# Moving the halo addition and the pool mixer's norm apply from VectorE to GpSimd in a two-layer decoder trunk

### What is the reference?

```python
def rms_norm(x, g):
    return x * lax.rsqrt(jnp.mean(x * x, axis=-1, keepdims=True) + 1e-6) * g

def pool_mixer(h, w, b, scale):          # 4 channel groups of 256, windows 2, 4, 8, 16
    csum = jnp.cumsum(h, axis=1)
    for gi, win in enumerate((2, 4, 8, 16)):
        c = csum[..., group gi]
        lo = jnp.pad(c, ((0, 0), (win, 0), (0, 0)))[:, :S]
        p[gi] = (c - lo) / count - h[..., group gi]
    return (jnp.einsum('bsgc,gcd->bsgd', p, w) + b) * scale

def conv_glu_ffn(h, w_in, conv_w, conv_b, w_out):   # d_ff 2816, causal depthwise conv, width 3
    a, g = split(causal_conv(h @ w_in, conv_w) + conv_b)
    return (a * silu(g)) @ w_out

for i in (0, 1):
    h = h + mixer[i](rms_norm(h, norm_mix[i]))      # 0: pooling, 1: attention, window 128
    h = h + conv_glu_ffn(rms_norm(h, norm_ffn[i]))
return rms_norm(h, norm_f)
```

### What was edited?

The halo addition of the conv (two columns of two chunks) becomes a step `ha` of GpSimd's list, and silu waits for it there. The whole of `x1` goes to GpSimd as a plain product of two tensors; the norm's vector is multiplied into the rows of the pool weights once at the start, on VectorE. The weights are loaded in float32 through the sync queue into two conv buffers. ScalarE's first step waits for these eight scalings. Of the pool mixer's four channel pairs, only the first keeps its sums within the in-projections.

```diff
-    at = (12, 13, 14, 15, 16, 17, 18, 19, 19, 20, 20, 21) if late else (1, 3, 5, 6, 8, 10, 12, 13, 15, 17, 19, 20)
-    for s, step in zip(at, small):
-        put(dve, s, step)
-    put(dve, 22, ("x1", m, 3), ("x1", m, 2), ("x2", m, 3), ("x2", m, 2), ("hp", m, 7), ("hp", m, 6))
-    put(dve, 23, ("x3", m, 3), ("x3", m, 2), ("x1", m, 1), ("x1", m, 0), ("hp", m, 5), ("hp", m, 4))
-    put(dve, 24, ("x3", m, 1), ("x3", m, 0), ("hp", m, 3), ("hp", m, 2))
+    for i, (a, b) in enumerate(((7, 6), (5, 4), (3, 2), (1, 0))):
+        at = (12, 20, 22, 23)[i]
+        put(pool, at, ("x1", m, a), ("x1", m, b))
+        at = (14, 21, 22, 23)[i]
+        if i < 3:
+            put(dve, at, ("x2", m, a), ("x2", m, b))
+        put(dve, at, ("x3", m, a), ("x3", m, b))
+    put(dve, 23, ("hp", m, 7), ("hp", m, 6))
+    put(dve, 24, ("hp", m, 5), ("hp", m, 4), ("hp", m, 3), ("hp", m, 2))
     put(dve, 25, ("hp", m, 1), ("hp", m, 0))
...
             out["dve"] += dve.get(s - 0.5, []) + [("tp", t, jj)] + dve.get(s, [])
+            out["pool"].append(("ha", t, jj))
             if jj % 2 == 1 and t < N - 1:
                 out["pool"].append(("hc", t, jj // 2))
...
+            off = W_OFF["pool"][0]
+            for k in range(2):
+                q.dma_start(out=acc[k][:, :, :], in_=wall_d[:, off + 1024 * k:off + 1024 * k + 1024].rearrange(
+                    "p (k t) -> p k t", k=2)).then_inc(d_pw, 16)
...
-            a.wait_ge(v_set, 8)
+            a.wait_ge(v_set, 16)
...
                 elif what == "si":
-                    a.wait_ge(v_cv, count["tp", n, s[2]])
+                    a.wait_ge(g_ha, count["ha", n, s[2]])
...
+            v.wait_ge(d_pw, 32)
+            for g in range(4):
+                for kc in range(2):
+                    o = g * 512 + kc * 256
+                    v.tensor_scalar(out=poolw[:, o:o + 256], in0=acc[g // 2][:, g % 2, kc * 256:kc * 256 + 256],
+                                    scalar1=pc(P_G + 2 * g + kc), scalar2=None, op0=ALU.mult).then_inc(v_set, 1)
...
-                    if n > 0:
-                        v.wait_ge(g_hc, count["hc", n - 1, jj // 2])
-                    v.wait_ge(v_rd, 2 * k + 2)
-                    v.tensor_tensor(out=buf[:, :, 0:2], in0=buf[:, :, 0:2], in1=hal[:, 2 * jj:2 * jj + 2, :],
-                                    op=ALU.add).then_inc(v_cv, 1)
...
-                elif what == "x1":
...
-                    x_op(v.tensor_copy(xn[c % 2][:, 0:16], halo[:, c, :]))
-                    m = v.scalar_tensor_tensor(out=xn[c % 2][:, 16:528], in0=hb(n)[:, c, :], scalar=pc(P_G + c),
-                                               in1=rst[0][:, :], op0=ALU.mult, op1=ALU.mult)
...
-                    x_op(v.tensor_copy(halo[:, c, :], xn[c % 2][:, 512:528]))
...
+                elif what == "ha":
+                    jj = s[2]
+                    k = count["tp", n, jj] - 1
+                    g.wait_ge(v_rd, 2 * k + 2)
+                    if n > 0:
+                        g.wait_ge(g_hc, count["hc", n - 1, jj // 2])
+                    buf = acc[k % NACC]
+                    g.tensor_tensor(out=buf[:, :, 0:2], in0=buf[:, :, 0:2], in1=hal[:, 2 * jj:2 * jj + 2, :],
+                                    op=ALU.add).then_inc(g_ha, 1)
...
+                elif what == "x1":
+                    c = s[2]
+                    if c == 7:
+                        g.wait_ge(a_rs[0], count["rs", n, 0])
+                        g.wait_ge(d_h[n % NH], 16 * (n // NH + 1))
+                    if count[s] > 2:
+                        g.wait_ge(v_pl, count[s] - 2)
+                        g.wait_ge(g_xh, count[s] - 2)
...
+                    g.tensor_copy(xn[c % 2][:, 0:16], halo[:, c, :]).then_inc(g_xs, 1)
+                    g.tensor_tensor(out=xn[c % 2][:, 16:528], in0=hb(n)[:, c, :], in1=rst[0][:, :], op=ALU.mult).then_inc(g_x1, 1)
+                    g.wait_ge(g_x1, count[s])
+                    g.wait_ge(g_xs, count[s])
+                    g.tensor_copy(halo[:, c, :], xn[c % 2][:, 512:528]).then_inc(g_xh, 1)
```

More of the change, by code:

```diff
@@ L61, in put @@
         where.setdefault(slot, []).extend(steps)
-    small = []
-    for a, b in ((7, 6), (5, 4)):
-        small += [("x1", m, a), ("x1", m, b), ("x2", m, a), ("x2", m, b), ("x3", m, a), ("x3", m, b)]
     if late:
@@ L269, in build @@
     for e, names in (("act", ("id", "si", "sq", "rs", "pe", "ek", "eq", "x")),
-                     ("dve", ("tp", "fo", "x1", "x2", "x3", "hp", "ev", "b", "rc", "tc", "eo", "ho")),
-                     ("pool", ("mu", "hc", "nr"))):
+                     ("dve", ("tp", "fo", "x2", "x3", "hp", "ev", "b", "rc", "tc", "eo", "ho")),
+                     ("pool", ("mu", "hc", "nr", "ha", "x1"))):
         for name in names:
@@ L405, in build @@
         a_rs = [sem(f"a_rs{i}") for i in range(2)]
-        v_set, v_t1, v_rd, v_cy, v_cv, v_fo, v_ap, v_x = (sem(n) for n in (
-            "v_set", "v_t1", "v_rd", "v_cy", "v_cv", "v_fo", "v_ap", "v_x"))
+        v_set, v_t1, v_rd, v_cy, v_cv, v_fo, v_ap = (sem(n) for n in (
+            "v_set", "v_t1", "v_rd", "v_cy", "v_cv", "v_fo", "v_ap"))
         v_nm = [sem(f"v_nm{i}") for i in range(2)]
@@ L410, in build @@
             "v_pl", "v_hp", "v_ev", "v_b", "v_rc", "v_tc", "v_eo", "v_ho"))
-        g_set, g_mu, g_hc, g_h1, g_nr = (sem(n) for n in ("g_set", "g_mu", "g_hc", "g_h1", "g_nr"))
+        g_ha, g_x1, g_xs, g_xh, g_set, g_mu, g_hc, g_h1, g_nr = (sem(n) for n in ("g_ha", "g_x1", "g_xs", "g_xh", "g_set", "g_mu", "g_hc", "g_h1", "g_nr"))
         g_ss = [sem(f"g_ss{i}") for i in range(2)]
@@ L614, in tensor_program @@
                     if n == 0 and c == 7:
-                        pe.wait_ge(d_pw, 16)
+                        pe.wait_ge(v_set, 16)
                     for kc in range(2):
@@ L769, in scalar_program @@
                     if n == NT:
-                        a.wait_ge(v_x, count["x3", n - 1, 0])
+                        a.wait_ge(v_pl, count["x3", n - 1, 0])
                     a.activation(out=kT[n % 2][:, gp, 128:640], in_=bank(key), func=AF.Identity, bias=pc(P_BK + gp)).then_inc(a_ek, 1)
@@ L813, in rst_free @@
             if pi == 0 and prev < NT:
-                a.wait_ge(v_x, count["x1", prev, 0])
+                a.wait_ge(g_x1, count["x1", prev, 0])
             else:
@@ L875, in vector_program @@
                     v.tensor_tensor(out=hb(n)[:, d, :], in0=bank(key), in1=hb(n)[:, d, :], op=ALU.add).then_inc(v_fo, 1)
-                elif what == "x1":
[L877 to L883, removed]
-                    x_op(v.tensor_copy(xn[c % 2][:, 0:16], halo[:, c, :]))
-                    m = v.scalar_tensor_tensor(out=xn[c % 2][:, 16:528], in0=hb(n)[:, c, :], scalar=pc(P_G + c),
-                                               in1=rst[0][:, :], op0=ALU.mult, op1=ALU.mult)
-                    m.then_inc(v_x, 1)
-                    v.wait_ge(v_x, count[s])
-                    after(small[0])
-                    x_op(v.tensor_copy(halo[:, c, :], xn[c % 2][:, 512:528]))
                 elif what == "x2":
@@ L893, in vector_program @@
                     w = 2 ** (c // 2 + 1)
+                    v.wait_ge(g_x1, count["x1", n, c])
                     after(small[0])
+                    if count[s] > 2:
+                        v.wait_ge(v_pl, count["x1", n, c] - 2)
                     x_op(v.tensor_tensor_scan(out=win[c % 2][:, :], data0=xn[c % 2][:, 16:528], data1=xn[c % 2][:, 16 - w:528 - w],
@@ L1021, in cast_piece @@
                 g.dma_start(out=wslot[i % NSLOT][:, 0:ncols], in_=wall_d[:, off:off + ncols]).then_inc(d_wc[i % NSLOT], 16)
-            off, ncols = W_OFF["pool"]
             g.memset(halo[:, :, :], 0.0).then_inc(g_set, 1)
-            g.dma_start(out=poolw[:, :], in_=wall_d[:, off:off + ncols]).then_inc(d_pw, 16)
             for i in range(NSLOT):
@@ L1052, in gpsimd_program @@
                     w1 = P_CW + (l * 3 + 1) * 44 + 4 * j
-                    g.wait_ge(v_cv, k)
+                    g.wait_ge(g_ha, k)
                     if n == NT - 1:
@@ L1070, in gpsimd_program @@
                                     in1=rec[:, u % 4, :].unsqueeze(2).to_broadcast([128, 4, 256]), op=ALU.mult).then_inc(g_nr, 1)
+                elif what == "x1":
[3 more added lines that the diff above has]
+                        g.wait_ge(d_h[n % NH], 16 * (n // NH + 1))
+                    if count[s] > 2:
+                        g.wait_ge(v_pl, count[s] - 2)
+                        g.wait_ge(g_xh, count[s] - 2)
+                    if count[s] > 8:
+                        g.wait_ge(g_xh, count[s] - 8)
+                    g.tensor_copy(xn[c % 2][:, 0:16], halo[:, c, :]).then_inc(g_xs, 1)
[3 more added lines that the diff above has]
+                    g.tensor_copy(halo[:, c, :], xn[c % 2][:, 512:528]).then_inc(g_xh, 1)
                 elif what == "ss":
```

### Where does the old version spend its time?

One profiled execution on the slowest core, in us unless ns is written; L12 is line 12 of the kernel. 1 busy time (PEld: TensorE's weight loads), 2 busy tenths in 40 slices (PEclk: granted clock), 3 DMA queues, 4 the chain that ended last, 5 costly groups with the idle time before them and its releaser, 6 DMA issues.

```text
span 2886.6 us, 43737 instructions; the slowest of 8 cores (2873.7 to 2886.6 us)
## 1 busy us (share of the span) xinstructions
PE 2389.2 (83%) x11582; PEld 1073.5 (37%) x11812; DVE 2026.5 (70%) x4404; ACT 1523.7 (53%) x2801; POOL 1166.0 (40%) x1284
## 2 busy tenths in 40 slices
PE   1199987969787889789888798898898898898997
PEld 0044433424243334334334344343343343343433
DVE  3779559676768686865956957947848758669584
ACT  2355244444444454754845836827737647547452
POOL 2445234343425251451542633623624624525432
PEclk9999998989899999999999999999999998999999
DMA  9045687888877644334334334335235244243352
GB/s 245 3 103 124 149 233 140 204 166 202 173 191 173 180 140 162 142 97 163 138 99 154 130 118 163 106 111 190 85 128 176 80 161 143 90 142 124 129 162 97
DMA packets 64176, 412.37 MB, mean 143 GB/s; under 512 B 7104, under 2 KB 7232, under 8 KB 31296
## 3 DMA queue, kind: packets, MB, share of 16 engines
q1 hardware_dynamic: 57456, 369.19, 39.4%
q0 software_dynamic: 6480, 40.37, 10.2%
HBM read 399.05 MB, written 73.40 MB: 164 GB/s over the span
## 4 chain that ended last, share of the span: by engine, by line
PE 48%; DVE 19%; issue 16%; ACT 7%; DMA 5%; POOL 3%; DVEq 1%; ACTq 0%; POOLq 0%; SPq 0%
PE ps L591 20%; PE ps L601 18%; DVE acc L864 4%; PE ps L629 4%; PE ps L693 4%; DVE acc L858 3%; DMA h<-x 2%; DVE region L968 2%; ACT acc L727 2%; ACT region L788 2%; DMA wslot<-wbf 2%; DVE hn L938 2%; ACT L710 1%; POOL act L1037 1%; DVE region L895 1%
## 5 line engine op out<-in xcount | busy, mean ns | idle before, releaser
L591 PE MATMUL ps<-hn,wslot 128*128 128x512 bf16 x5493 | 1303.3, 392 | 228.0 <-DVE acc L864 185.3
L591 PEld LDWEIGHTS ps<-hn,wslot 128*128 128x128 bf16 x5632 | 553.8, 100 | 935.2 <-issue 355.7
L727 ACT ACTIVATE acc<-ps,par_s 128x512 f32<-128x512 f32 x704 | 522.6, 768 | 345.9 <-PE ps L591 344.2
L1037 POOL TENSOR_TENSOR act<-acc 128x512 bf16<-128x512 f32 x330 | 423.2, 1295 | 576.6 <-ACT acc L733 576.3
L601 PE MATMUL ps<-act,wslot 128*128 128x512 bf16 x2607 | 602.8, 387 | 53.0 <-POOL act L1037 48.1
L858 DVE SCALAR_TENSOR_TENSOR acc<-ps,par_s,acc 128x511 f32<-128x511 f32 x704 | 498.1, 741 | 147.5 <-ACT acc L727 145.8
L748 ACT ACTIVATE sq<-h 128x512 bf16<-128x512 f32 x320 | 198.5, 626 | 596.1 <-DVE h L875 273.1
L864 DVE SCALAR_TENSOR_TENSOR acc<-ps,par_s,acc 128x510 f32<-128x510 f32 x704 | 490.2, 736 | 0.0
L601 PEld LDWEIGHTS ps<-act,wslot 128*128 128x128 bf16 x2640 | 261.7, 99 | 381.5 <-issue 88.3
L875 DVE TENSOR_TENSOR h<-ps,h 128x512 f32<-128x512 f32 x128 | 88.3, 690 | 356.5 <-PE ps L601 356.5
L1092 POOL TENSOR_TENSOR sacc<-sacc,sq 128x512 f32<-128x512 f32 x200 | 239.0, 1195 | 243.3 <-ACT sq L748 237.6
(11 more groups left out here) (65 smaller groups left out, 1577.8 us busy)
## 6 DMA issues: line engine op xcount, KB each, us to landing
wslot<-wbf SPq DMA_DIRECT2D x186, 1024.0 KB, 5.8
wslot<-wbf SPq DMA_DIRECT2D x112, 704.0 KB, 4.2
h<-x SPq DMA_DIRECT2D x8, 2048.0 KB, 22.6
mid<-h SPq DMA_DIRECT2D x32, 512.0 KB, 7.1
h<-mid SPq DMA_DIRECT2D x8, 2048.0 KB, 9.4
out<-h SPq DMA_DIRECT2D x16, 1024.0 KB, 8.5
wbf<-wall POOLq DMA_DIRECT2D x15, 1024.0 KB, 14.1
wslot<-wall POOLq DMA_DIRECT2D x11, 1024.0 KB, 9.0
```

The source lines that it names most:

```text
L591: m = pe.matmul(bank(s + (ag,)), w[:, kc * 512 + sub * 128:kc * 512 + sub * 128 + 128], hn_of(n)[:, kc, :], start=(kc == 0), stop=(kc == K ...
L727: a.activation(out=acc[k % NACC][:, ag, :], in_=bank(key), func=AF.Identity, bias=pc(cb), scale=pc(w2)).then_inc(a_id, 1)
L1037: g.tensor_tensor(out=act_of(n)[:, jj, :], in0=acc[k % NACC][:, 0, :], in1=acc[k % NACC][:, 1, :], op=ALU.mult).then_inc(g_mu, 1)
```

### How fast was the old version?

| | |
|---|---|
| median of 3 runs | 2913.2 us (2885.25 to 3079.58) |
| profiled execution, its own time | 2887.66 us |
| its span (slowest core) | 2886.6 us |
| busy: TensorE | 2389.2 us, 83% |
| busy: VectorE | 2026.5 us, 70% |
| busy: ScalarE | 1523.7 us, 53% |
| busy: GpSimd | 1166.0 us, 40% |
| spans of the eight cores | 2873.7 to 2886.6 us |
| mean granted TensorE clock of the cores | 0.953 to 0.961 |

### Did it help?

The edit cost 1.4% of the run time.

The changed kernel is slower: it takes 1.0137 times as long as the kernel before (95% interval 1.0093 to 1.018). The profiled execution took 2922.64 us with a span of 2921.6 us, against 2887.66 us and 2886.6 us. The median of all four runs, 3014.95 us, takes in two that ran with a lower TensorE clock on four cores and isn't used; the ratios here leave such runs out.

What follows compares the result with a forecast made beforehand. The prediction took TensorE to set the time, often waiting in the in-projections for VectorE's last conv tap. Its terms, attention, pool in-projections and out-projections, summed as 2888 - 45 - 50 + 60 = 2853 us, range 2805 to 2915 us.

Steps and rivals of the forecast that it cites:

- The out-projections: Six pool passes: bank free some 8 us later, last product 1 to 2 us later; about 10 us a pass, 60 us lost.
- The start: Start-up: perhaps 5 us lost to the pool weights' scaling, which ScalarE awaits, about as much regained from two engines sharing the mixer.
- loses perhaps 5 us ... and gets about as much back: Start-up: loss from ScalarE awaiting the pool weights' scaling, offset by VectorE and GpSimd sharing the mixer.
- The pool passes' in-projections: VectorE called the slower engine while the conv runs; relieving it gains 50 of about 71 us of TensorE's bank waits.
- Attention: Attention passes: about 67 us of halo additions leave VectorE, which has slack between bursts; 45 of 114 us of waits gained.
- The prediction's way to a slower kernel: In-order GpSimd delays silu, probabilities and bank releases; conv gain lost, 10 us lost per pool pass: 2950 us; slower by over 2%: 0.15.

### Why was the prediction wrong?

The forecast was a gain of 35 us, 2853 us with a range of 2805 to 2915 us. The kernel became slower, 1.0137 times before (1.0093 to 1.018). The main cause is the order of VectorE's list: in each pool pass the residual adds that free the two pool banks had been put behind work that waits for GpSimd's norm applies. TensorE's wait for them, over the whole span, rose from 57.8 to 115.7 us, and the out-projection stretches became 52.1 us longer. The start lost another 27.5 us, 16.3 because ScalarE was held until the pool weights had landed and been scaled, and 8.2 by the same late residual adds. Against this stood gains of 30.1 us in attention and 14.4 us in the in-projections of the pool passes. With the residual adds alone put early, the kernel took 0.9882 times before (0.9862 to 0.9902); with the scaling of the pool weights moved off the start's path as well, 0.981 (0.9792 to 0.9827).

Point by point:

- **The out-projections, forecast 60 us lost: right in mechanism, near in size.** The forecast was that the pool bank comes free 8 us later and the last product of the gate 1 to 2 us later. In the pass for tile 4 they came 11.0 and 2.6 us later, TensorE's wait at that place grew from 3.50 to 11.93 us, and six stretches lost 52.1 us. Putting the adds early, with the norm applies left on GpSimd, took 71 us back, so the loss was the order's and not the move's. The forecast counted this order in the passes and left it out at the start, where tiles 0 and 1 go through the same steps.
- **The start, forecast about even: wrong.** The step that failed was "loses perhaps 5 us ... and gets about as much back". The pool weights landed 15.58 us after VectorE had done its other constants. ScalarE's first square, which now waits for them, began at 48.70 us instead of 26.56 us, and the first in-projection came 27.5 us later. With the scaling done later it came 16.3 us sooner, and with the residual adds early as well another 8.2 us; 3.0 us are left. The two engines sharing the mixer gave nothing back: from the first norm matmul to the first in-projection it took 113.7 us, against 108.3 us before, and with both repairs 108.5 us. The trace of before could have warned: in its first 60 us the DMA engines were busy 98% of the time, so that data queued for loading there land late.
- **The pool passes' in-projections, forecast 50 us gained: wrong.** They gained 14.4 us. The prediction had 71 us of waits for VectorE's last tap here; it was 63.9 us, as its window for attention, 1220 to 2780 us, left out some of the attention passes (121.4 of 185.3 us are theirs). The failed step was to take this wait for VectorE's slowness. Some 41 us of it came in three long waits (15.2, 15.1 and 10.8 us); by each of them ScalarE stood at a tile's load for 17.2, 17.5 and 13.2 us, and VectorE's conv taps had nothing to work on. With the squares five slots later the kernel before gained 39.6 us in four of these stretches and took 0.9862 times before (0.9839 to 0.9884); the same edit in the changed kernel left the two only 1.4 us apart there. Without that wait, a stretch of 80.5 us had TensorE busy for 77.8 us, so VectorE's rate was no longer what mattered.
- **Attention, forecast 45 us gained: right in direction, measured 30.1 us.** The prediction took half of the halo additions' 134.0 us, 67 us, as lying here; it was 86.3 us, 198 of the 352 additions. The wait for a conv bank fell by 36.1 us (121.4 to 85.3), that for the last products by 15.9 us (17.4 to 1.5), and the in-projection matmuls took 16.8 us less (756.4 to 739.6), at a granted clock of 0.96 in both; why they did stays open. But TensorE's wait for the normalized probabilities grew by 28.5 us (22.0 to 50.5). In GpSimd's list they now stand behind a halo addition that waits for the last tap of its own slot. The prediction's way to a slower kernel, GpSimd's order making its results late, came true for the probabilities, but it didn't eat the conv's gain. With the halo addition alone moved the wait was 49.5 us, so it is this step that causes it.

The terms as measured: 2887 + 52 + 27.5 - 14.4 - 30.1 = 2922 us. The start, put at about nothing, and two gains that were put too high all erred in the same direction, and the loss in the out-projections, put 8 us too high, made up little of it. The halo addition by itself would have made the kernel faster, 0.9829 times before (0.9808 to 0.985). Moving the norm apply and the sums gained nothing in the in-projections on top of that (455.4 us in the changed kernel, 454.5 us with the halo addition alone).

### What carries over to other kernels?

When work is moved to another engine, look at what stands behind it in the lists of both: here a residual add came 11 us later than before with its data long ready, which held TensorE up because that add frees a PSUM bank; it stood behind a step that waits for the other engine. Before a wait "for VectorE" is taken for VectorE's rate, sort it by length; one long wait among short ones points to something else upstream, here ScalarE at a DMA. A new wait at the start of a kernel costs the time until its data have landed, here 16.3 us, and not the time of the operation, here 2.19 us for eight scalings. And an order of steps that is used in two places costs in both.

### What did the runs show of the hardware?

The halo addition on VectorE had a median of 165 ns, a mean of 381 ns and a longest of 2078 ns before, for four elements a partition. On GpSimd it had a median of 201 ns, a mean of 247 ns and a longest of 1117 ns. Of those before, 92 took over 300 ns, 90.1 us of the 134.0 us. A copy of 16 columns shows what happens. Its median is 0.17 us; in this timeline of the kernel before it took 1.15 us:

```profile
796.35 1.27 POOL L1037 TENSOR_TENSOR act<-acc 128x512 bf16<-128x512 f32 x1
796.51 1.15 DVE L890 COPY halo<-region 128x16 f32<-128x16 f32 x1 [0.17 <-DVE region L885]
```

It ends within 0.04 us of GpSimd's product. The Trainium skill, "SBUF — State Buffer", section "Who interferes with whom", says that the two engines share a pair of ports as an exclusive lock: a VectorE instruction with two SBUF inputs, or a copy in a two-port mode, and a GpSimd instruction that reads SBUF block each other, and the second one waits. The trace agrees with that for these small operations: of the 92 long halo additions, 79 ended within 0.15 us of the end of a GpSimd instruction that overlapped them.

The delay can be longer than one instruction. In the changed kernel two differences of 0.69 us median (two SBUF inputs each) took 6.01 us, the first of them 5406 ns, until 816.38 us, while GpSimd ran five instructions back to back, until 815.82 us. That GpSimd held the ports all this time is the likely reading; no run here tested it. Timeline of the changed kernel, VectorE and then GpSimd:

```profile
810.97 6.01 DVE L905 SCALAR_TENSOR_TENSOR region<-region 128x512 bf16<-128x512 f32 x2 [0.25 <-DVE slast L893]
816.90 0.74 DVE L870 SCALAR_TENSOR_TENSOR acc<-ps,par_s,acc 128x511 f32<-128x511 f32 x1
```

```profile
810.97 1.17 POOL L1110 TENSOR_TENSOR sacc<-sacc,sq 128x512 f32<-128x512 f32 x1
812.08 1.26 POOL L1031 TENSOR_TENSOR act<-acc 128x512 bf16<-128x512 f32 x1
813.31 0.19 POOL L1046 TENSOR_TENSOR acc<-acc,hal 128x4 f32<-128x4 f32 x1
813.46 1.15 POOL L1110 TENSOR_TENSOR sacc<-sacc,sq 128x512 f32<-128x512 f32 x1
814.57 1.25 POOL L1031 TENSOR_TENSOR act<-acc 128x512 bf16<-128x512 f32 x1
```

VectorE's next conv tap came only after that, and TensorE then waited 4.48 us for a bank. If the reading is right, filling up GpSimd can slow the engine that it was meant to relieve. The conv taps themselves, with one input in PSUM and one in SBUF, kept their mean: 741 and 736 ns before, 742 and 738 ns after.
